# Holding back attention value products beside the row-sum products, with uneven shares of dense work

## What was changed

`pv` is no longer issued batch by batch. A batch is held while fewer than four steps are owed and its chunk has not ended; then `pv` of all owed steps is issued, followed by their `ones`. For B two batches (four steps) are released together, for A the whole chunk of up to three steps. The share of dense matmuls behind a B batch is weighted 1.2 for the first, held batch of each pair (`idx % 4 == 0`) and 0.8 for the second; A batches keep 1.0. The total of matmuls, exponentials and dense work is the same.

```diff
@@ -742,6 +742,7 @@
         XBK, YBK = 4, 5
+        owed = []
         st_n = [0]
@@ -777,6 +778,7 @@
             def exp(self):
+                assert all(st.slot != self.slot for st in owed)
                 lo, hi, p_ = self.lo, self.hi, self.pair
@@ -871,7 +873,7 @@
-        weights = [1.0 for _ in all_b]
+        weights = [1.0 if bt[0].kind == "A" else 1.2 if bt[0].idx % 4 == 0 else 0.8 for _, bt in all_b]
         left_b = [sum(x for x, (w, _) in zip(weights, all_b) if w == k) for k in range(4)]
@@ -966,7 +968,6 @@
         carry = 0.0
-        owed = []
         biased = set()
@@ -974,10 +975,11 @@
                 start_batch(all_b[started][1])
                 started += 1
-            for st in bt:
-                st.pv()
             owed.extend(bt)
-            if len(owed) == 4 or bt[-1].last:
+            held = len(owed) < 4 and not bt[-1].last
+            if not held:
+                for st in owed:
+                    st.pv()
                 for st in owed:
                     st.ones()
                 owed.clear()
```

## The program it belongs to

```python
qa, ka, va, za, qb, kb, vb, zb, ga, gb = split(x @ w_in)
ya = windowed_sink_attention(qa, ka, va, sink_a)        # 8 heads, 2 kv heads, |t - s| <= 128, ALiBi
ya = (ya * silu(za)) @ w_proj_a
qh, kh = axial_rope(rms_norm_heads(qb)), axial_rope(rms_norm_heads(kb))
yb = blockwise_global_attention(qh, kh, vb)             # 8 heads, 2 kv heads, all 2048 keys
yb = (yb * silu(zb)) @ w_proj_b
y = (sigmoid(ga + b) * ya + sigmoid(gb + b) * yb) @ w_out
out = layer_norm(DN_ALPHA * x + y) * ln_g + ln_b
```

## Where the time went without the edit

| | |
|---|---|
| time, median of 3 runs | 658.12 us (656.56 to 658.15) |
| profiled execution, own time | 658.44 us |
| its span, slowest core (core 7) | 656.5 us (cores 651.8 to 656.5) |
| PE (TensorE matmul) busy | 599.5 us, 91% |
| ACT (ScalarE) busy | 390.4 us, 59% |
| DVE (VectorE) busy | 374.1 us, 57% |
| chain that ended last | PE 77%, DVE 9%, issue 5%, ACT 4%, DMA 3% |

### One profiled run, no edit

The page is one execution under the profiler, slowest core; times in us unless marked ns, Lnnn a source line. Parts: engine busy times, 40 slices in busy tenths (PEclk is TensorE's granted clock), DMA queues, the critical chain, the costliest instruction groups (busy, mean ns, idle before and its releaser), DMA issues.

```text
span 656.5 us, 15062 instructions; the slowest of 8 cores (651.8 to 656.5 us)
## 1 busy us (share of the span) xinstructions
PE 599.5 (91%) x5128; PEld 237.8 (36%) x5128; DVE 374.1 (57%) x740; ACT 390.4 (59%) x515; POOL 127.2 (19%) x193
## 2 busy tenths in 40 slices
PE   2789988998899999999999999999999999999990
PEld 0356643333233333333333333333333333344440
DVE  3088861334647353546775755366668445498467
ACT  0055678887586677665757576766786687721220
POOL 2267634011001111110131111011211110113022
PEclk9789999999899999999999999999999999999996
DMA  8986907935105444422455624345673423436303
GB/s 120 140 139 111 140 2 148 172 44 122 33 1 98 65 65 65 66 28 39 97 109 117 130 51 90 55 65 101 110 210 66 110 28 58 66 129 134 59 1 129
DMA packets 26779, 57.71 MB, mean 88 GB/s; under 512 B 3024, under 2 KB 5200, under 8 KB 26448
## 3 DMA queue, kind: packets, MB, share of 16 engines
q0 software_dynamic: 21520, 39.36, 39.5%
q1 hardware_dynamic: 5184, 17.38, 7.6%
HBM read 86.65 MB, written 8.39 MB: 145 GB/s over the span
## 4 chain that ended last, share of the span: by engine, by line
PE 77%; DVE 9%; issue 5%; ACT 4%; DMA 3%; POOL 1%; DVEq 0%; ACTq 0%; POOLq 0%
PE PS L257 76%; DMA SZ<-ws 3%; ACT PT L266 3%; DVE G L272 1%; DVE O L269 1%; ACT G L266 1%; DVE T L269 1%; DVE D L835 1%; PE PS L405 1%; DVE QB L272 1%; DVE STT L579 1%; DVE WR L269 0%; DVE SZ L272 0%; DVE QA L272 0%; DVE R L840 0%
## 5 line engine op out<-in xcount | busy, mean ns | idle before, releaser
L266 ACT ACTIVATE PT<-PS 128x1024 bf16<-128x1024 f32 (+1 forms) x304 | 293.7, 1018 | 105.2 <-PE PS L257 103.2
L257 PE MATMUL PS<-XT,WROT 128*128 128x512 bf16 x896 | 220.3, 382 | 4.0 <-DVE G L272 3.7
L257 PEld LDWEIGHTS PS<-XT,WROT 128*128 128x128 bf16 x896 | 77.4, 98 | 118.2 <-issue 44.4
L276 POOL DMA_DIRECT2D WROT<-wg x100 | 53.4, 536 | 289.6 <-PE PS L257 288.7
L257 PE MATMUL PS<-PT,VX 128*32 128x512 bf16 (+3 forms) x1376 | 98.0, 359 | 10.4 <-DVE O L269 7.7
L257 PE MATMUL PS<-QB,KB 64*128 64x512 bf16 x512 | 80.9, 383 | 5.9 <-ACT PT L266 5.1
L272 DVE SCALAR_TENSOR_TENSOR G<-G,PS 128x512 f32<-128x512 f32 x64 | 43.0, 683 | 71.5 <-PE PS L257 64.6
L266 ACT ACTIVATE G<-PS,CVH 128x512 f32<-128x512 f32 x64 | 44.1, 688 | 62.5 <-PE PS L257 62.5
L257 PE MATMUL PS<-SZ,XT 128*128 128x384 bf16 (+1 forms) x256 | 59.7, 380 | 16.3 <-DMA XT<-xT 15.5
L257 PE MATMUL PS<-SZ,WR 128*128 128x512 bf16 x256 | 63.9, 380 | 1.9 <-ACT G L266 1.5
L257 PE MATMUL PS<-WR,T 128*128 128x512 bf16 x256 | 60.7, 380 | 0.4 <-DVE T L269 0.2
(11 more groups left out here) (68 smaller groups left out, 440.4 us busy)
## 6 DMA issues: line engine op xcount, KB each, us to landing
WROT<-wg POOLq DMA_DIRECT2D x100, 256.0 KB, 6.8
T<-x SPq DMA_DIRECT2D x8, 512.0 KB, 6.2
out<-T SPq DMA_DIRECT2D x8, 512.0 KB, 2.9
QB<-x SPq DMA_DIRECT2D x6, 512.0 KB, 6.1
out<-QB SPq DMA_DIRECT2D x6, 512.0 KB, 3.0
SZ<-ws POOLq DMA_DIRECT2D x8, 256.0 KB, 9.6
XT<-xT POOLq DMA_DIRECT2D x2, 1024.0 KB, 9.4
WR<-wo POOLq DMA_DIRECT2D x8, 256.0 KB, 18.5
```

The lines of the kernel that those rows point to most:

```text
L257: s.op("pe", lambda e: e.matmul(out, lhsT=lhsT, rhs=rhs, start=start, stop=stop, skip_group_check=skip), reads=reads, writes=writes)
L266: s.op("act", lambda e: e.activation(out=out, in_=in_, func=func, **kw), reads=reads, writes=writes)
L276: s.op(eng, lambda e: e.dma_start(out=out, in_=in_), reads=reads, writes=writes, dma=True)
```

## Timing with the edit

Run time stayed within half a per cent, down by 0.46%.

The changed kernel takes 654.46 us (median of 7 runs, 653.18 to 655.37), against 658.12 us: the ratio is 0.9954, 95% interval 0.9944 to 0.9965, so 2.3 to 3.7 us faster where 10 were forecast. The profiled execution took 654.64 us, its span on the slowest core is 653.0 us. In some executions four cores have a lower clock and the time is longer; medians here count them, ratios and ranges leave them out.

A forecast was written before the change was run, and what follows sets the result against it. The prediction took TensorE as the limit in the attention windows. Savings of 10.5 and 6 us, less 2.5, 2 and 2 us given back, made 10 us, to 648 us, range 640 to 655.

The forecast's parts named there:

- Fewer separate runs of value products: TensorE in attention: one separate run fewer per held batch, 96 times 0.11 us, about 10.5 us saved.
- The first value products of a chunk no longer wait for bank 4: Chunk starts: value products come a batch later, behind scores and dense work, removing some 6 of 7.7 us waiting.
- What the first window gives back: First window: held batches shorter than their 1.94 us of exponentials; its 2.5 us saving and 2 us more are lost.
- 1.94 us of exponentials fit into a batch of 2.9 us: Later attention windows: a batch's exponentials, 1.94 us, fit into some 2.9 us, so TensorE sets the pace.
- Dense banks: Longer dense runs: dense banks are wanted earlier, giving back 2 us.
- The warning case: Uneven TensorE work starves ScalarE, then stalls TensorE: 0.3 us at 64 held B batches, 19 us, 661 us; slower 0.06.

## Review

### Why the prediction was right in direction and wrong in size

**Main cause.** On the slowest core, over the four attention windows (one for each block of 512 queries), the change saves 20.8 us on the value products, and 19.0 us come back: 10.1 us in scores that wait for exponentials and 8.9 us in dense matmuls and row sums, of which 5.7 us are listed waits for the two dense banks. 654.46 us against 658.12 is what is left. With the exponentials and the bias products cut to a quarter of their columns the same change is worth 17.6 us in place of 3.0 (ratios to the kernel before 0.9512 with it and 0.9779 without): the scores give back 0.4 us and the dense work 4.8. This shows that the 10.1 us in the scores come from ScalarE's pace. For the dense part it does not part the causes, since that cut lightens VectorE too.

The forecast was 16.5 us of saving and 6.5 us given back; 20.8 and 19.0 were measured. Of the 12.5 us more that came back, 6.9 are the dense matmuls and row sums, 3.8 the scores of the last window and 1.4 those of the first. 4.3 us more saving than forecast hide a part of the miss.

**Fewer separate runs of value products: right.** The forecast was 96 held batches at 0.11 us, 10.5 us. Sixteen value products in one run take 0.87 us from start to start where two runs of eight took 0.55 and 0.44, and over the windows 11.0 us of the 20.8 are left for this part once the listed waits are taken off. The Trainium skill, "TensorEngine Tiling (Array Packing)", section Key Properties, says that changing the tiling mode drains TensorE; the traces agree, with about 0.12 us where value products (128*32) are followed by dense work (128*128), and none where row sums of their own mode follow.

**The first value products of a chunk no longer wait for bank 4, their output bank in PSUM: right, and too low.** Forecast 6 us; waits ahead of and in the value products fell by 9.8 us, of which 7.5 for that bank and the rest for a bias product and a ScalarE copy. But it was taken as a saving in full. Part of the backlog that VectorE has at the end of a chunk is passed to what TensorE does next: at the start of one chunk 1.43 us of waiting for bank 4 became 1.82 us of waiting for a dense bank. With only the first batch of each chunk held, value products took 13.1 us less, dense work and row sums 4.4 and scores 6.2 us more; that kernel took 653.74 us.

**What the first window gives back: about right for the window, and missing elsewhere.** The forecast gave back 4.5 us there, that window's saving of 2.5 us and 2 more; its scores gave back 5.9. The window grew from 113.4 to 114.3 us, and without the hold in it the kernel takes 654.38 us, the same as with it: nothing is gained there that the runs can tell, and a held batch has only scores and three or four dense matmuls, less than its exponentials need. The step that failed, beside the size of the dense term below, is the claim, left at the whole of the later windows, that 1.94 us of exponentials fit into a batch of 2.9 us. That was the length of a batch before the change. In the two middle windows the exponentials still fit (scores 0.2 and 0.1 us more). But after the change the held batch is the short one, and with seven dense matmuls behind it in the last window (0.54 + 1.62 = 2.16 us from scores to scores) the next scores take 0.79 us in place of 0.54. The scores of the last window took 3.8 us more, and the window grew by 2.2 us. With equal dense shares six dense matmuls stand there, the scores take 1.01 us and the kernel 663.97 us; with weights of 1.5 and 0.5 in place of 1.2 and 0.8 the scores take 0.54 us and the kernel 652.00. The forecast should have worked out the length of the shorter batch in each window, and set the exponentials with their start (2.4 us from scores to unhindered scores, 2.16 + 0.25) against that.

**Dense banks: named, and the most mis-sized term of the sum.** Forecast 2 us, measured 8.9 us with the row sums, about 2 us or more in each window. Listed waits for the dense banks about doubled, from 5.8 to 11.5 us. With short exponentials 4.8 us of the 8.9 remain, and 4.4 us appear with the first batch of each chunk alone held. That the rest comes from gates that stand behind exponentials in ScalarE's queue fits the 0.97 us wait for ScalarE that the weights of 1.5 and 0.5 brought, but no run isolates it, and the cause of the dense part as a whole stays open.

**The warning case.** Stalls of 0.3 us at 64 held batches, 19 us and 661 us in all, was put at 6 in 100. Its mechanism is what happened, at 10.1 us in place of 19, and with equal dense shares it comes in full: scores took 19.8 us more than before, and the kernel 663.97 us.

### What to carry to other kernels

When work is moved between the slots of a software pipeline, work out the new length of the shortest slot, in each stage, and hold it against the time that the coupled engine needs from its release to its result; a mean over slots hides the stall. A wait behind another engine's queue is not always saved by moving the waiter: look at what the next instruction needs, and where that stands in the same queue. Uneven filler that restores equal slots is part of such a change, not a detail: here it was the difference between 664 us and 654.5 us.

### What the runs showed of the hardware

A wait of 0.25 us of TensorE left no idle time in the records: the scores' start-to-start time rose from 0.54 to 0.79 us, while the listed gap was nil, since the record of the matmul before ends some 0.17 us after the next could start (0.39 us long, 0.21 us apart), and the little that was left was not listed. Listed score waits rose by 6.5 us (5.8 to 12.3 over all attention), the scores' real time by 10.1. The Trainium skill, "Perfetto Trace Analysis", section Optimization Strategy, advises to find the gaps between slices and says that consistent bubbles can mean too few buffers; here the bubble repeated behind most held batches of the last window and was no listed gap at all, and only distances between starts showed it.

TensorE's clock fell to 1.2 GHz for stretches of 3.4 us inside attention, and at different places on different cores. On core 7 there is one in either kernel (near 165 us before, near 97 us after), both in the first window, so the tables above compare like with like. Both came while TensorE had been waiting: it was busy for 2.15 of the 4 us from 162 us before, and for 2.27 of the 4 us from 92 us after. Core 1 of the changed kernel has a second one near 305 us, and its second window took 130.2 us where core 7's took 128.7. Windows of different cores are to be compared with that in mind.
